# Index stage: GpSimd sums the heads of every fourth item of the last three prompt tiles, and zeroes the padded queries ahead of the last keys' store

## The diff under test

The items of the last full chunk (tiles 12 to 15, four pieces each) were taken in pairs. Now tile 12's are still taken in pairs, and those of tiles 13, 14 and 15 in fours, one tile after the other, with the eight heads inside. The fourth item of each four, 512 keys wide, is pooled: GpSimd takes its 24 units. For a pooled unit ScalarE writes the relu into one of two buffers of its own (in the space of `xin`), and GpSimd multiplies it by the head's weight in place and then adds it to the sum: two instructions where VectorE had one, with a wait between them. The first head is one multiplication. GpSimd's padding of the sample queries (eight small copies for each of the 16 sample units) now stands in the same order as the units, two sample units ahead. The memset of the padded queries is put ahead of the store of the last keys.

```diff
         def units_of(tiles):
 
             items = [(t, c, w) for t in tiles if t in SEL for c, w in even_pieces(keys_of(t))]
-            return [(item, h) for i in range(0, len(items), 2) for h in range(IH) for item in items[i:i + 2]]
+            by = [items[i:i + 2] for i in range(0, len(items), 2)]
+            if tiles[-1] == TILES - 1:
+                head = len(even_pieces(keys_of(tiles[0])))
+                tail = items[head:]
+                by = by[:head // 2] + [tail[i:i + 4] for i in range(0, len(tail), 4)]
+                pooled.extend(part[3] for part in by if len(part) == 4)
+            return [(item, h) for part in by for h in range(IH) for item in part]
+        pooled = []
...
+        prelu = xin[:, 2, :].rearrange("p (s c) -> p s c", s=2)
+        pool_done, pool_weighed = sem("pool_done"), sem("pool_weighed")
+
+        def relu_of(n, w):
+
+            if n in pool_at:
+                return prelu[:, pool_at.index(n) % 2, 0:w]
+            return relu[:, vector_at.index(n) % 4, 0:w]
...
-                store_keys(NC - 1)
                 pool.wait_ge(proj, 20)
                 pool.wait_ge(x_st[1], 128)
                 nc.gpsimd.memset(qpad[:].bitcast(F32), 0.0).then_inc(pad_zero, 1)
+                store_keys(NC - 1)
                 pool.wait_ge(pad_zero, 1)
                 pool.wait_ge(q_lo, 8 * NC)
                 pool.wait_ge(q_hi, 8 * NC)
-                for i, h in enumerate(sample_h):
+
+                def pad(i):
                     if i >= 2:
                         pool.wait_ge(sim_ready, sample_at[i - 2] + 1)
                     for s in range(NB):
                         last = nc.gpsimd.tensor_copy(qpad[:, i % 2, s, s * NT:(s + 1) * NT],
-                                                     qs[:, 0, h, s * NT:(s + 1) * NT])
+                                                     qs[:, 0, sample_h[i], s * NT:(s + 1) * NT])
                     last.then_inc(pad_done, 1)
+
+                def unit(n, item, h, before):
+                    t, c0, w = item
+                    if t == ST and sample_at.index(n) + 2 < len(sample_at):
+                        pad(sample_at.index(n) + 2)
+                    if item not in pooled:
+                        return
+                    acc = S[:, SOFF[t] + c0:SOFF[t] + c0 + w]
+                    pool.wait_ge(relu_done, n + 1)
+                    if h == 0:
+                        ins = nc.gpsimd.tensor_scalar(acc, relu_of(n, w), b.wi[:, t, h:h + 1], None, ALU.mult)
+                    else:
+                        pool.wait_ge(pool_done, pool_at.index(before) + 1)
+                        nc.gpsimd.tensor_scalar(relu_of(n, w), relu_of(n, w), b.wi[:, t, h:h + 1], None, ALU.mult
+                                                ).then_inc(pool_weighed, 1)
+                        pool.wait_ge(pool_weighed, pool_at.index(n) - pool_at.index(n) // IH)
+                        ins = nc.gpsimd.tensor_tensor(acc, acc, relu_of(n, w), ALU.add)
+                    ins.then_inc(pool_done, 1)
...
+                pool.wait_ge(wi_done, NC)
+                pad(0)
+                pad(1)
+                schedule(nothing, nothing, nothing, nothing, unit, nothing, nothing)
...
                     act.wait_ge(sim_ready, n + 1)
-                    wait(act, acc_done, n - 3)
-                    nc.scalar.activation(relu[:, n % 4, 0:w], PS[:, 4 + n % 3, 0:w], ACT.Relu, scale=ID ** -0.5
+                    if n in pool_at:
+                        wait(act, pool_done, pool_at.index(n) - 1)
+                    else:
+                        wait(act, acc_done, vector_at.index(n) - 3)
+                    nc.scalar.activation(relu_of(n, w), PS[:, 4 + n % 3, 0:w], ACT.Relu, scale=ID ** -0.5
                                          ).then_inc(relu_done, 1)
...
                 schedule(turn, nothing, done, back, unit, keys, nothing)
-                dve.wait_ge(acc_done, NU)
+                dve.wait_ge(acc_done, len(vector_at))
+                dve.wait_ge(pool_done, len(pool_at))
```

More of the change, by code:

```diff
@@ L287, in schedule, with note @@
             assert len(left) <= 4 * len(units[NC - 1])
-        sample_at = []
-        schedule(*[lambda *_: None] * 4, lambda n, item, h, _: sample_at.append(n) if item[0] == ST else None,
-                 *[lambda *_: None] * 2)
+        sample_at, vector_at, pool_at = [], [], []
+        def note(n, item, h, before):
+            if item[0] == ST:
+                sample_at.append(n)
+            (pool_at if item in pooled else vector_at).append(n)
+        schedule(*[lambda *_: None] * 4, note, *[lambda *_: None] * 2)
         sample_h = [h for _, h in units[NC - 1]]
         NU = sum(len(u) for u in units)
+        prelu = xin[:, 2, :].rearrange("p (s c) -> p s c", s=2)
[4 more added lines that the diff above has]
+            return relu[:, vector_at.index(n) % 4, 0:w]
         with nc.Block() as block:
@@ L357, in _, with nothing @@
                         last = nc.gpsimd.tensor_copy(qpad[:, i % 2, s, s * NT:(s + 1) * NT],
-                                                     qs[:, 0, h, s * NT:(s + 1) * NT])
+                                                     qs[:, 0, sample_h[i], s * NT:(s + 1) * NT])
                     last.then_inc(pad_done, 1)
+                def unit(n, item, h, before):
[15 more added lines that the diff above has]
+                    ins.then_inc(pool_done, 1)
+                def nothing(*_):
+                    pass
+                pool.wait_ge(wi_done, NC)
+                pad(0)
+                pad(1)
+                schedule(nothing, nothing, nothing, nothing, unit, nothing, nothing)
                 pool.wait_ge(x_st[0], 192)
@@ L563, in unit @@
                     t, c0, w = item
+                    if item in pooled:
+                        return
                     if t in (8, 12) and before < 0 and h == 0:
@@ L569, in unit @@
                     if h == 0:
-                        ins = v.tensor_scalar(acc, relu[:, n % 4, 0:w], b.wi[:, t, h:h + 1], None, ALU.mult)
+                        ins = v.tensor_scalar(acc, relu_of(n, w), b.wi[:, t, h:h + 1], None, ALU.mult)
                     else:
-                        dve.wait_ge(acc_done, before + 1)
-                        ins = v.scalar_tensor_tensor(acc, relu[:, n % 4, 0:w], b.wi[:, t, h:h + 1], acc,
+                        dve.wait_ge(acc_done, vector_at.index(before) + 1)
+                        ins = v.scalar_tensor_tensor(acc, relu_of(n, w), b.wi[:, t, h:h + 1], acc,
                                                      ALU.mult, ALU.add)
```

## The program it belongs to

```python
s = jnp.einsum('bqhd,bld->bqhl', qi.astype(F32), ki_all.astype(F32)) * IDX_DIM ** -0.5
score = jnp.einsum('bqh,bqhl->bql', wi.astype(F32) * IDX_HEADS ** -0.5, jax.nn.relu(s))
...
top_val, top_idx = lax.top_k(score, k_sel)
```

## Baseline

| | |
|---|---|
| median of 3 runs | 2674.2 us (2669.78 to 2676.3) |
| profiled execution | 2674.24 us, span 2672.4 us |
| PE / PEld busy | 2510.6 us (94%) / 2182.2 us (82%) |
| DVE / ACT / POOL busy | 1902.4 us (71%) / 1412.5 us (53%) / 772.6 us (29%) |
| the eight key steps | about 240 to 269 us from the span's start |
| the sample tile's 16 units with 64 prompt units | about 270 to 335 us |

### Profiler output for the unedited kernel

One profiled execution on the slowest core, in us unless ns is written; L12 is line 12 of the kernel. 1 busy time (PEld: TensorE's weight loads), 2 busy tenths in 40 slices (PEclk: granted clock), 3 DMA queues, 4 the chain that ended last, 5 costly groups with the idle time before them and its releaser, 6 DMA issues. The chain is left out here.

```text
span 2672.4 us, 39681 instructions
## 1 busy us (share of the span) xinstructions
PE 2510.6 (94%) x14786; PEld 2182.2 (82%) x14787; DVE 1902.4 (71%) x3221; ACT 1412.5 (53%) x2560; POOL 772.6 (29%) x779
## 2 busy tenths in 40 slices
PE   8998979999999999999989967999999988999997
PEld 7887879999999888999966645777787777888886
DVE  4799788898998899587268856777776667443342
ACT  4677667767776651234346644655555555222221
POOL 1001333434343333346346753322121031000000
PEclk9999989999999999999989979999999999999999
DMA  7330063223235333567245542221110047422210
GB/s 268 102 95 4 1 227 106 85 89 94 78 95 186 108 103 95 198 198 233 80 139 171 168 156 85 85 59 50 44 44 24 21 140 242 172 87 95 95 64 24
DMA packets 188632, 294.70 MB, mean 110 GB/s; under 512 B 29450, under 2 KB 133781, under 8 KB 186902
## 3 DMA queue, kind: packets, MB, share of 16 engines
q1 hardware_dynamic: 165641, 220.30, 26.2%
q0 software_dynamic: 22800, 71.88, 7.6%
HBM read 181.92 MB, written 110.20 MB: 109 GB/s over the span
## 5 line engine op out<-in xcount | busy, mean ns | idle before, releaser
L836 PE MATMUL PS<-project_wh,project_xh 128*128 128x256 f32 x1224 | 347.6, 284 | 0.0
L836 PE MATMUL PS<-project_wl,project_xh 128*128 128x256 f32 x1224 | 346.8, 283 | 0.0
L836 PE MATMUL PS<-project_wh,project_xl 128*128 128x256 f32 x1224 | 346.7, 283 | 0.0
L2362 DVE TENSOR_TENSOR attend_ptl<-PS,attend_pth 128x512 fp32r<-128x512 f32 x272 | 185.2, 687 | 170.5 <-ACT attend_pth L2220 170.1
L836 PE MATMUL PS<-project_xh,project_wh 128*128 128x384 f32 (+1 forms) x848 | 303.3, 358 | 2.1 <-DMA project_xl<-x_parts 2.1
L836 PE MATMUL PS<-project_xh,project_wl 128*128 128x384 f32 (+1 forms) x848 | 303.3, 358 | 0.0
L836 PE MATMUL PS<-project_xl,project_wh 128*128 128x384 f32 (+1 forms) x848 | 303.2, 358 | 0.0
L948 DVE TENSOR_SCALAR_CACHE_REDUCE spare_spare<-all_S,project_cand 128x768 bf16<-128x768 f32 (+8 forms) x288 | 291.5, 1036 | 0.0
L836 PEld LDWEIGHTS PS<-project_wh,project_xh 128*128 128x128 f32 x1224 | 235.0, 192 | 0.0
L2220 ACT CAST attend_pth<-PS 128x512 fp32r<-128x512 f32 x272 | 156.5, 582 | 148.3 <-PE PS L2035 143.9
L836 PEld LDWEIGHTS PS<-project_wl,project_xh 128*128 128x128 f32 x1224 | 234.8, 192 | 0.0
(11 more groups left out here) (344 smaller groups left out, 6122.3 us busy)
## 6 DMA issues: line engine op xcount, KB each, us to landing
project_raw<-in_w_in SPq DMA_DIRECT2D x80, 512.0 KB, 4.0
featT<-project_st POOLq DMA_DIRECT2D x66, 192.0 KB, 2.5
all_S<-featT SPq DMA_DIRECT2D x12, 1024.0 KB, 5.6
featT<-project_st POOLq DMA_DIRECT2D x44, 256.0 KB, 2.3
x_parts<-index_s_x POOLq DMA_DIRECT2D x10, 1024.0 KB, 7.3
gate_s<-project_st POOLq DMA_DIRECT2D x68, 128.0 KB, 3.0
gate_a<-project_st POOLq DMA_DIRECT2D x68, 128.0 KB, 2.3
ssd_x<-x_tok SPq DMA_DIRECT2D x17, 512.0 KB, 5.1
```

Of the source, the lines that this page charges most:

```text
L836: last = nc.tensor.matmul(PS[:, r % 8, 0:w], lhsT, rhs, start=(k == 0 and j == 0), stop=(k == KT - 1 and j == 2))
L2362: v.tensor_tensor(pt[1][:, c % 3].rearrange("p h c -> p (h c)"), PS[:, PT_BANK[c % 3], :], pt[0][:, c % 3].rearrange("p h c -> p (h c)"), ...
```

## Measured

Change in run time: +0.8%.

The changed kernel takes 2694.8 us (median of 4 runs, 2690.27 to 2698.17) against 2675.25 us before in the same comparison: ratio 1.008, 95% interval 1.0065 to 1.0094, so some 20 us slower. It was forecast at 2671.5 us.

What follows compares the result with a forecast made beforehand. VectorE was taken to bound the eight key steps and TensorE the 16 sample-unit periods. Key steps -4.7 us and end +1.3 us, about -3.4 us, gave 2671.5 us, in 2665.5 to 2678.5 us.

Steps and rivals of the forecast that it cites:

- the engine to watch: Sample units' periods: GpSimd pads 1.87 us, idles 1.99 us; a pooled unit's 1.97 us fills that gap exactly.
- relieving VectorE there could gain nothing: 16 sample-unit periods: ScalarE works 2.53 us, then waits 1.33 us for TensorE, so less VectorE work shortens nothing.
- GpSimd's room in a period: Sample units' periods: GpSimd idle for 1.99 us beside 1.87 us of padding.
- Its rule: Sample units: GpSimd falls behind perhaps 0.1 to 0.3 us a period; padding two units ahead and two relu buffers absorb it.
- The step that failed: Pooled unit on GpSimd: multiplication put near the one-input cast of the same width, 0.64 us.
- The second wrong size: Sample units' periods: GpSimd's padding taken at 1.87 us a period, as in the kernel before.
- The addition, sized at 1.33 us: Pooled unit on GpSimd: addition 1.33 us, with the multiplication together 1.97 us, and a wait between.
- strongest other side: Sample units: GpSimd's two instructions near 2.7 us, 14 periods lose 10 us, about 2677 us, or 2683 if copies stretch; slower 0.08.
- The expected gain: Eight key steps: about 3.8 us each becomes 3.2 to 3.3, so the sample units start 4 to 5 us earlier.
- The end: Behind the last relu: GpSimd needs about 2 us where VectorE needed 0.7, so 1.3 us is given back.

## Review

### Why the prediction was wrong

**The main cause.** While the last 64 prompt units run behind the sample tile's 16 units, GpSimd has more to do per period (one sample unit with its four prompt units) than any other engine, and the period became GpSimd's. It pads the next sample unit's queries (2.8 us in eight small copies), multiplies (1.57 us) and adds (1.29 us): 5.67 us from one padding to the next in a typical period, where TensorE paced the kernel at 3.7 to 3.9 us. From the sixth sample unit on, nine of eleven start on TensorE 0.1 us after a padding has ended. The stretch grew from 65.8 to 84.9 us, GpSimd was busy for 81.4 us of that, and these 19.1 us are the whole loss. It was shown from both sides. With the eight copies made one, and everything else kept, the kernel took 2678.2 us, beside 2672.6 for the kernel before; with the multiplication left out and the copies kept, 2673.1 us. Taking either load off GpSimd brings its period to about 4 us, and the loss goes, but for some 4 us with the copies made one, which stay open.

**What was right.** The forecast named this stretch and GpSimd as the engine to watch, saw that TensorE and not VectorE paced it, so that relieving VectorE there could gain nothing, and found GpSimd's room in a period: 1.99 us idle beside 1.87 us of padding. Its rule held as well: GpSimd may fall behind by 0.1 to 0.3 us a period, and padding two units ahead absorbs it. With a GpSimd period of 4.01 us, the multiplication left out, the kernel was no slower than before by anything clear (ratio 1.0009, 0.9998 to 1.0021).

**The step that failed: the multiplication was sized at 0.64 us,** from a cast of the same width; the kernel before has no multiplication by a scalar on GpSimd. It takes 1.56 us at the least and up to 2.58. Reading the weight per partition isn't the reason: with a constant it takes 1.49 us, and the kernel stays at 2696.4 us. On GpSimd this multiplication and that cast, with one input each, are not the same price; whether the cast's other output type has a part in it was not tried. A nearer row was at hand: the one by which the addition was priced, 1.33 us, is itself a multiplication, of two tensors. With both instructions at that price their sum is 2.66 us, near the 2.86 measured and not 1.97. The Trainium skill's page "GPSIMD Engine Reference", section "4.1 Engine selection", calls one-input elementwise work there "roughly line-rate"; the 512-wide multiplication at 1.49 to 1.57 us, slower than the two-input addition at 1.29, does not agree.

**The second wrong size: the padding was kept at 1.87 us.** It takes 2.8 us in the changed kernel. Its eight copies now mostly start 0.1 us behind the start of VectorE's run of units, where they had started 0.4 us ahead of it, and more copies end up waiting for units: 42 of the 128 copies took over 0.25 us and ended 0.05 to 0.06 us behind the end of a unit, against 26 before. One such copy, and the unit whose end at 290.49 us it follows; a copy alone takes 0.19 us:

```profile
289.84 0.72 POOL L377 CAST index_qpad_qpad<-index_qs 128x16 fp32r<-128x16 f32 x1
289.75 0.74 DVE L623 SCALAR_TENSOR_TENSOR all_S<-index_relu,all_wi,all_S 128x512 f32<-128x512 f32 x1
```

The addition, sized at 1.33 us, measured 1.29. The sum was put at 1.87 + 0.64 + 1.33 = 3.84 us, just within a period of 3.86; it measured 2.8 + 1.57 + 1.29 = 5.66, and multiplication and padding are each 0.93 us of the difference. With both sizes right the forecast would have been clearly slower. The prediction had this as its strongest other side (two instructions near 2.7 us, copies that stretch too, 2683 us), with a chance of 0.08 for anything slower by over 0.3%: the way was right, and both excesses were larger.

**The expected gain was not there either.** Taking a unit from VectorE in each of the eight key steps was to save 0.5 to 0.6 us a step. The steps together lasted 26.4 instead of 27.5 us, and with only those eight units on GpSimd 27.3 us; that kernel measured 2674.1 us, ratio 1.0001 (0.9992 to 1.001). VectorE's remaining 512-wide unit in each step stretched from 745 to 1163 ns beside GpSimd, which gives back 0.42 of the 0.75 us taken away, and the two 384-wide ones from 614 to 674 ns, which gives back another 0.12; two of the steps grew to 3.9 and 4.6 us. The Trainium skill's page "SBUF — State Buffer", section "SBUF: two separate sides", says that a VectorE instruction with two SBUF inputs and a GpSimd instruction that reads SBUF exclude each other for a whole instruction. The trace agrees in part. The copies that wait end just behind a unit, as told above, and VectorE's split, with one input from PSUM, kept its price. But twelve of VectorE's units began and ended while a multiplication of GpSimd was under way; here one such unit and the multiplication around it:

```profile
263.02 1.10 DVE L623 SCALAR_TENSOR_TENSOR all_S<-index_relu,all_wi,all_S 128x512 f32<-128x512 f32 x1
262.50 1.96 POOL L393 TENSOR_SCALAR index_xin<-index_xin,all_wi 128x512 f32<-128x512 f32 x1 [0.18 <-POOL all_S L396]
```

Both were slowed (0.75 and 1.56 us undisturbed), and neither kept the other out for its whole length.

**The end.** GpSimd was to end 2 us behind the last relu where VectorE needed 0.7. It ended 3.8 us behind it (354.62 against 350.85), since it was still adding the unit before when the last relu was done; VectorE had ended 1.3 us behind it. So 2.5 us were lost at the end and not 1.3, which is small beside the rest.

### What to carry to other kernels

Before work goes to an engine with idle time, add up that engine's whole period, old work and new, with a measured price for each operation on that engine; a cast's price doesn't stand for a multiplication's. Leave room between that sum and the pacing period, since instructions of VectorE and GpSimd can stretch one another: here the eight copies went from 1.87 to 2.8 us though nobody changed them. Many small copies on the engine that is to take the work are the first thing to merge: eight copies of 2.8 us became one of at most 0.8. Even that only took most of the loss away; no variant tried here was faster than the kernel before.

### What was not expected of the hardware

- GpSimd's multiplication of 128 x 512 fp32 by a scalar took 1.56 us with VectorE idle and up to 2.58 beside it. VectorE's, of the same size, took 0.49 us in the same kernel.
- Sixteen-column copies on GpSimd have a median of 195 ns and a longest of 733 ns in the changed kernel (their line in the trace, shown below: count, shortest, median and longest ns, first and last start). Their median was 196 ns before, too: what has changed is how many of them wait for a unit of VectorE, 42 instead of 26.

```profile
L377 POOL CAST index_qpad_qpad<-index_qs x128: 186/195/733, 241.0 to 344.7; 128x16 fp32r<-128x16 f32 x128
```

- The memset of the padded queries, put earlier, did not cease to hold VectorE up, but held up other instructions. Before, it ran from 239.81 us beside two casts of VectorE that took 2.48 us together; after, from 217.65 us, beside two multiplications that took 2.98 us instead of 0.94, while the same two casts took 0.36. Neither showed in the time: the changed kernel's trace lagged by 1.1 us ahead of the memset (214.14 instead of 213.02) and by 1.1 us at the first split of the key steps.
